# Turning the residual in groups of eight, taking rows of scales by transposes and writing the copy of the index keys at eviction in a float32 forward pass of two transformer blocks

## The chip, the cores and the metric

The kernel runs on one core of a Trainium2 chip. The metric is the time of one execution on the device, in microseconds (us); three runs were timed. The profile is of one further execution.

## What is computed

The program takes 256 tokens of 1024 features and sends them through two blocks. Everything is float32.

```python
def first_block(x, ...):
    x = x + 0.5 * _swiglu(_rmsnorm(x, n1_g), ffn1_w_in, ffn1_w_out)
    h = _rmsnorm(x, n2_g)
    qa, ka, va, qb, kb, vb, qi, ki, wi, ga, gb = split(h @ w_in)
    o_a = _mixer_a(qa, ka, va, rel_bias)
    o_b = _mixer_b(qb, kb, vb, qi, ki, wi)
    merged = sigmoid(ga) * (o_a @ w_branch_a) + sigmoid(gb) * (o_b @ w_branch_b)
    x = x + merged @ w_out
    x = x + 0.5 * _swiglu(_rmsnorm(x, n3_g), ffn2_w_in, ffn2_w_out)
    return _rmsnorm(x, nf_g)

def second_block(x, ...):
    for i in range(4):
        m = mixer[i % 3](rms_norm(h, norm_gains[i, 0]))
        h = h + rms_norm(m, norm_gains[i, 1])
        f = squared_relu_mlp(rms_norm(h, norm_gains[i, 2]), ...)
        h = h + rms_norm(f, norm_gains[i, 3])
    return h
```

The mixers of the second block are stick-breaking attention, a short convolution, gated linear attention (GLA), and stick-breaking attention again. In the first block `_mixer_b` scores keys with 8 index heads of 64 columns (`qi`) against one shared index key of 64 columns (`ki`), weighs them with 8 numbers (`wi`), and lets each query attend to its best 64 keys.

## The kernel before, in words

**Stages.** `stage_list` writes the program down as a list of stages, and each engine has a function for each kind: `bound` (add to the residual, normalize), `gated` and `squared` (the two kinds of feed-forward layer), `lin` (the wide projection of a mixer, with the mixer's own work woven into it), the mixers, `branch`, `turn`, `out`, `store`. Every engine runs its own queue in a fixed order; semaphores tie them together.

**Products.** A float32 number is split into two parts (hi and lo) of the type float32r. `split_mm` makes one product of a 128x128 block by up to 512 columns from three matmuls (hi by hi, hi by lo, lo by hi; L2111, L2112, L2113). Weights come from memory in parts of 1 MB, each of four panels of 512 columns; ScalarE writes the hi part (L690, L695), VectorE the lo part (L1279, L1282). In the `squared` layers the steps from the third on are done turned (`up_turned`): per block one matmul of 512 columns (L2200) and one of 256 (L2202).

**A job.** `counted_job(t, bank, parts)` makes 512 columns of a projection for one tile of 128 tokens: eight blocks (k = 0 to 7) of three matmuls. `first_jobs` runs the first four jobs of a `gated`, `squared` or `lin` stage: job 0 for tile 0, job 1 for tile 0, job 0 for tile 1, job 1 for tile 1. In a `lin` stage job j follows for both tiles, with the mixer's steps called in between its blocks (`ab_between` and its like). In the first mixer `job_width` cuts job 2 (its third projection, columns 1024 to 1535) to `SMALL` = 392 columns: 128 of `kb`, 64 of `ki`, the same 64 of `ki` again, 128 of `vb` and 8 of `wi`. The host puts `ki` twice into the weights, because two index heads share a 128-row tile and each needs the key in its own half.

**Evictions.** ScalarE's `evac(j, t)` (L814) scales a job's bank by the row's norm and writes it to `proj`, then signals. For job 2 of the first mixer GpSimd waits for that signal, and rotates the first 16 columns of all 20 heads of 64 columns in `proj` (L2033, L2036, L2037), the copy of the index key among them, tile 0 and then tile 1. TensorE's first `ab_turn` (L2430), in job 3 of tile 1 before block 4, waits for both tiles' rotation.

**Turning the residual.** The activations must stand with features on partitions. `turn_half(s, t, half)` transposes four 128x128 blocks of tile t (L2349), after a wait for that half of the row (`x_half`, counted up by VectorE's residual update, L1333 or L1337), and signals. ScalarE (L834) and VectorE (L1316) then write the hi and lo parts, half by half. There are 11 stages `first_jobs` that turn tile 1's halves in job 1 of tile 0, before blocks 4 and 6. Tile 0's halves are turned at the end of the stage ahead: in five `out` stages before blocks 2 and 4 (or 4 and 6) of the last output bank, and in five feed-forward layers between the rows of the tail of `down_tile` (the places in `x_at`). The very first turn of tile 0 stands alone: eight transposes in a row. Nine transposes of the identity follow it (`keep_clock`, L2105). The other 21 pairs have 6 or 12 matmuls between their two groups of four. Two `turn` stages turn another tensor (`arena`), half by half.

**Rows of scales.** Where the turned layout is used, the norm's scales are needed along a row. `rows_of_scales` (L2181), once in each of four `squared` stages, and the GLA mixer (L2803), once, multiply a column of `stat`, broadcast to 128 (or 96) columns, by the identity, for both tiles.

Of the kernel before, what the change touches and what calls it, by code (L numbers as in the profile page):

```python
# [15 lines left out]
P = 128  # L16
SEQ = 256
NT = SEQ // P
D = 1024
# [19 lines left out]
C_QB, C_QI, C_KB, C_KI, C_VB, C_WI = 0, 512, 1024, 1152, 1280, 1408  # L39
C_QA, C_KA, C_VA, C_GA, C_GB = 1536, 2048, 2560, 3072, 4096  # L40
PCOLS = 5120
C_SMALL, SMALL = C_KB, C_WI + 8 - C_KB
ROPE_HEADS = 20
TOPK = 64
SPAN = 384
# [224 lines left out]
def build(nc, x_in, w_parts, gains, first_in, const_in, suffix_in, bias_line, conv_w, gla_low, gla_up, gla_b, out):  # L270
    STAGES, TOTAL = stage_list()

    with ExitStack() as ctx:
# [233 lines left out]
        def job_width(mix, j):  # L507

            return SMALL if mix["kind"] == "mix_ab" and BANK * j == C_SMALL else BANK
# [165 lines left out]
        def _(act):  # L675
# [127 lines left out]
            def lin(s):  # L803
                jobs, part0 = 2 * s["doubles"], s["n_part"]
                mix = s["woven"]
                tight = s["woven_kind"] in ("mix_ab", "mix_sb", "mix_gla")

                def evac(j, t):

                    act.wait_ge(norm_ready, s["norms"])  # L810
                    act.wait_ge(job_done, s["n_job"] + nth_job(j, t))
                    bank = lin_bank(2 if tight and j > 2 else j, t)
                    width = job_width(mix, j)
                    ins = nc.scalar.activation(proj[:, t, j * BANK:j * BANK + width], ps[:, bank, 0:width], ACT.Copy,  # L814
                                               scale=stat[:, RS, ROW_NORM + t:ROW_NORM + t + 1])
                    ins.then_inc(lin_evac if t == NT - 1 else lin_first, 1)

                if mix["kind"] == "mix_gla":
                    act.wait_ge(low_gained, 1)
                    nc.scalar.activation(WLOW_HI, WLOW_RAW, ACT.Copy).then_inc(wlow_hi_ready, 1)  # L820
                    nc.scalar.activation(WUP, wup[:], ACT.Copy).then_inc(wup_hi_ready, 1)
                evac(0, 0)
                evac(1, 0)
                hi_to(part0 + 6)
                evac(0, 1)
                hi_to(part0 + 8)
                evac(1, 1)
                {"mix_ab": ab_lin, "mix_sb": sb_lin, "mix_conv": conv_lin, "mix_gla": gla_lin}[mix["kind"]](mix, part0, evac)
# [1268 lines left out]
        def _(pe):  # L2097
# [41 lines left out]
            def first_jobs(s, bank_of, parts_of):  # L2139

                turn = s["turns_here"]

                def tile0(k):
                    if k % 4 == 0:
                        turned(s, 0, k // 4)

                def tile1(k):
                    if k % 4 == 0:
                        turned(s, 1, k // 4)

                def turns_tile1(k):
                    if k in (4, 6):
                        turn_half(turn, 1, k // 2 - 2)

                if turn["add"] is None:
                    for half in range(2):
                        turn_half(turn, 0, half)
                    keep_clock(6, 9)
                counted_job(0, bank_of(0, 0), parts_of(0), tile0)
                counted_job(0, bank_of(1, 0), parts_of(1), turns_tile1)  # L2160
                counted_job(1, bank_of(0, 1), parts_of(0), tile1)
                counted_job(1, bank_of(1, 1), parts_of(1))

            def ffn(s, gated):
# [12 lines left out]
                def rows_of_scales():  # L2177

                    pe.wait_ge(norm_ready, s["norms"])
                    for t in range(NT):  # L2180
                        ins = nc.tensor.matmul(ps[:, 3, t * P:(t + 1) * P],  # L2181
                                               stat[:, RS, ROW_NORM + t:ROW_NORM + t + 1].to_broadcast([P, P]), ident,
                                               start=True, stop=True)
                    ins.then_inc(row_ps, 1)

                def up_turned(i, j, u):
# [114 lines left out]

                places = [(i, j, kk) for i in tail for j in range(downs) for kk in range(2)]
                turn_at = {places[1]: 0, places[3]: 1}
                x_at = {}
                if nxt is not None:
                    low, high = (4, 5) if nxt["final"] else (2, 3) if gated else (4, 6)
                    x_at = {places[low]: 0, places[high]: 1}

                def after_tile0(i, j, kk):
                    if not kind_turned and (i, j, kk) in turn_at:  # L2310
                        turn_hidden(iters - 1, turn_at[i, j, kk])

                def after_tile1(i, j, kk):
                    if (i, j, kk) in x_at:
                        turn_half(nxt, 0, x_at[i, j, kk])

                down_tile(0, tail, after_tile0)
                down_tile(1, tail, after_tile1)
# [169 lines left out]
            def ab_tail(s, mix, out):  # L2488
# [38 lines left out]
                def rows(t, c, ks):  # L2527
                    for k in ks:
                        n = n0 + 2 * c + k // 4
                        if t == 0 and k % 4 == 0:  # L2530
                            weights(n)
                        if c == 0 and k % 4 == 0:
                            turned(out, t, k // 4)
                        if c == 1 and k == 0:
                            turned(out, t, 1)
                        if (t, c) == (1, 1) and k in (2, 4):
                            turn_half(nxt, 0, k // 2 - 1)
                        ins = split_mm(ps[:, 2 * t + c, :], xhi[:, k, t * P:(t + 1) * P], xlo[:, k, t * P:(t + 1) * P],
                                       n, k % 4, k == 0, k == KT - 1)
                        if t == 1 and k == 3:  # L2540
                            ins.then_inc(w_used, 1)
                        if k == KT - 1:
                            ins.then_inc(acc_ready, 1)
# [135 lines left out]
            def sb_out(s, mix):  # L2679

                n0, nxt = s["n_part"], s["turn_next"]

                def rows(t, c, ks):
                    for k in ks:
                        n = n0 + 2 * c + k // 4
                        if t == 0 and k % 4 == 0:
                            weights(n)
                        if (t, c) == (0, 0) and k % 2 == 0:
                            pe.wait_ge(xlo_ready, 4 * mix["n_xt"] + k // 2 + 1)
                        if (t, c) == (1, 1) and k in (4, 6):  # L2690
                            turn_half(nxt, 0, k // 2 - 2)
                        ins = split_mm(ps[:, 2 * t + c, :], xhi[:, k, t * P:(t + 1) * P], xlo[:, k, t * P:(t + 1) * P],
                                       n, k % 4, k == 0, k == KT - 1)
                        if t == 1 and k == 3:
                            ins.then_inc(w_used, 1)
                        if k == KT - 1:
                            ins.then_inc(acc_ready, 1)

                rows(0, 0, [0])
                sb_scores(mix, 7)  # L2700
                sb_values(mix, 3)
                rows(1, 0, [0])
                pe.wait_ge(lin_evac, mix["n_lin"])
                sb_sums(mix, 4)
                rows(0, 0, [1])
                rows(1, 0, [1])
                sb_sums(mix, 5)
                rows(0, 0, [2])
                rows(1, 0, [2])
                rows(0, 0, [3])  # L2710
                sb_values(mix, 4)
                sb_sums(mix, 6)
                rows(0, 1, [0, 1])
                sb_values(mix, 5)
                rows(1, 0, [3])
                sb_sums(mix, 7)
                rows(0, 1, [2, 3])
                sb_values(mix, 6)
                rows(0, 0, [4, 5])
                sb_values(mix, 7)  # L2720
                rows(0, 1, [4, 5])
                rows(1, 0, [4])
                rows(0, 0, [6, 7])
                rows(0, 1, [6, 7])
                rows(1, 0, [5, 6, 7])
                rows(1, 1, range(KT))
# [35 lines left out]
            def conv_out(s, mix):  # L2762
# [3 lines left out]
                def rows(t, c, ks):  # L2766
                    for k in ks:
# [2 lines left out]
                            weights(n)  # L2770
                        if (t, c) == (0, 0) and k % 2 == 0:
                            pe.wait_ge(xlo_ready, 4 * mix["n_xt"] + k // 2 + 1)
                        if (t, c) == (1, 1) and k in (2, 4):
                            turn_half(nxt, 0, k // 2 - 1)
                        ins = split_mm(ps[:, 2 * t + c, :], xhi[:, k, t * P:(t + 1) * P], xlo[:, k, t * P:(t + 1) * P],
                                       n, k % 4, k == 0, k == KT - 1)
                        if t == 1 and k == 3:
# [17 lines left out]
            def gla_low(s):  # L2795
# [4 lines left out]
                                     xs[:, k, :, :].rearrange("p h n -> p (h n)"), start=(k == 0), stop=(k == KT - 1))  # L2800
                pe.wait_ge(norm_ready, s["norms"])
                for t in range(NT):
                    ins = nc.tensor.matmul(ps[0:96, 1, t * P:(t + 1) * P],  # L2803
                                           stat[:, RS, ROW_NORM + t:ROW_NORM + t + 1].to_broadcast([P, 96]), ident,
                                           start=True, stop=True)
                ins.then_inc(low_ready, 1)

            def gla_gates():
# [116 lines left out]
            def gla_out(s, mix):  # L2925
# [3 lines left out]
                def rows(t, c, ks):  # L2929
                    for k in ks:  # L2930
# [4 lines left out]
                            turned(s, t, k // 4)  # L2935
                        if (t, c) == (0, 1) and k == 4:
                            turned(s, 0, 1)
                        if (t, c) == (1, 1) and k in (2, 4):
                            turn_half(nxt, 0, k // 2 - 1)
                        ins = split_mm(ps[:, 2 * t + c, :], xhi[:, k, t * P:(t + 1) * P], xlo[:, k, t * P:(t + 1) * P],  # L2940
                                       n, k % 4, k == 0, k == KT - 1)
                        if t == 1 and k == 3:
# [112 lines left out]
```

## Time and profile before

| | |
|---|---|
| median of three runs | 1742.85 us (1742.76 to 1743.29) |
| the profiled execution's own time | 1742.8 us |
| its span, first to last instruction | 1740.7 us |
| TensorE matmuls | 1725.8 us busy (99%), 8569 instructions |
| TensorE weight loads | 1425.7 us busy (82%) |
| VectorE | 1184.8 us (68%) |
| ScalarE | 1041.0 us (60%) |
| GpSimd | 145.8 us (8%) |
| moved from memory | 308.05 MB, 178 GB/s |

The chain of waits that ended last lies on TensorE. Matmuls are pipelined: a record's duration runs from its start to its end and overlaps the next one's, so what a matmul costs in a row of them is the time from its start to the next one's start.

### The profile page before, as it was taken

How to read it: one execution, taken by the hardware profiler on the slowest of the kernel's cores; microseconds unless marked ns; L12 is line 12 of the kernel's file. 1: busy time of each engine (PE TensorE's matmuls, PEld its weight loads, DVE VectorE, ACT ScalarE, POOL GpSimd, SP SyncE). 2: the span in 40 equal slices, each digit the busy share in tenths (PEclk: the TensorE clock that was granted, in tenths of full speed). 3: DMA queues.
4: the chain of work that ended last, by engine and by line, in shares of the span. 5: the costliest groups of instructions: out<-in, count | busy, mean ns of one | idle time of the engine just before them, and what ended most of it. 6: DMA issues, size and time to landing. Idle time of an engine off the chain costs nothing. (4 is left out here: it accounts for less than half of the span.)

```text
span 1740.7 us, 22543 instructions
## 1 busy us (share of the span) xinstructions
PE 1725.8 (99%) x8569; PEld 1425.7 (82%) x8569; DVE 1184.8 (68%) x1677; ACT 1041.0 (60%) x1653; POOL 145.8 (8%) x121
## 2 busy tenths in 40 slices
PE   8999999999999999999999999999999999999998
PEld 7888887788888877888888888887888888778887
DVE  6756567677666777766577766588776657777664
ACT  7755567757565766644475644477664447666542
POOL 0000011200000010211000111002021100102110
PEclk9999999999999999999999999999999999999999
DMA  8555454255554533555444555453455555326552
GB/s 322 200 183 196 154 210 146 97 194 197 190 194 157 218 121 122 205 187 184 186 185 170 213 186 190 170 205 146 157 203 185 184 186 187 129 114 216 186 191 73
DMA packets 44987, 310.55 MB, mean 178 GB/s; under 512 B 5232, under 2 KB 5616, under 8 KB 8400
## 3 DMA queue, kind: packets, MB, share of 16 engines
q1 hardware_dynamic: 44464, 307.96, 48.4%
q8 instruction: 68, 1.11, 0.3%
q0 software_dynamic: 272, 1.05, 0.2%
q14 instruction: 39, 0.32, 0.1%
q10 hardware_dynamic: 144, 0.11, 0.0%
HBM read 308.05 MB, written 1.05 MB: 178 GB/s over the span
## 5 line engine op out<-in xcount | busy, mean ns | idle before, releaser
L1282 DVE SCALAR_TENSOR_TENSOR wlo<-raw,first,whi 128x512 fp32r<-128x512 f32 x704 | 501.9, 775 | 120.3 <-ACT whi L695 119.8
L695 ACT ACTIVATE whi<-raw,first 128x512 fp32r<-128x512 f32 x704 | 449.6, 714 | 100.7 <-PE ps L2113 85.8
L2111 PE MATMUL ps<-whi,xs 128*128 128x512 f32 (+1 forms) x1184 | 475.9, 402 | 1.7 <-DVE wlo L1282 1.6
L2113 PE MATMUL ps<-whi,xs 128*128 128x512 f32 (+1 forms) x1184 | 461.8, 390 | 0.0
L2112 PE MATMUL ps<-wlo,xs 128*128 128x512 f32 (+1 forms) x1184 | 460.7, 389 | 0.0
L1279 DVE TENSOR_TENSOR wlo<-raw,whi 128x2048 fp32r<-128x2048 f32 x110 | 251.5, 2307 | 68.1 <-ACT whi L690 68.1
L2111 PE MATMUL ps<-whi,hhi 128*128 128x512 f32 x720 | 282.9, 393 | 0.4 <-DVE hlo L1410 0.4
L2113 PE MATMUL ps<-whi,hlo 128*128 128x512 f32 x720 | 280.8, 390 | 0.0
L2112 PE MATMUL ps<-wlo,hhi 128*128 128x512 f32 x720 | 280.5, 390 | 0.0
L2200 PE MATMUL ps<-xs,whi 128*128 128x512 f32 x768 | 273.4, 400 | 0.0
L2111 PEld LDWEIGHTS ps<-whi,xs 128*128 128x128 f32 x1184 | 222.4, 188 | 49.3 <-issue 4.1
L2113 PEld LDWEIGHTS ps<-whi,xs 128*128 128x128 f32 x1184 | 222.2, 188 | 47.2
L2112 PEld LDWEIGHTS ps<-wlo,xs 128*128 128x128 f32 x1184 | 222.8, 188 | 40.4
L690 ACT ACTIVATE whi<-raw 128x2048 fp32r<-128x2048 f32 x110 | 209.6, 1912 | 72.8 <-PE ps L2113 63.8
L2202 PE MATMUL ps<-xs,wlo 128*128 128x256 f32 x768 | 215.7, 281 | 0.0
L2200 PEld LDWEIGHTS ps<-xs,whi 128*128 128x128 f32 x768 | 144.3, 188 | 35.1
L2111 PEld LDWEIGHTS ps<-whi,hhi 128*128 128x128 f32 x720 | 135.2, 188 | 29.2 <-DVE hlo L1410 0.8
L2113 PEld LDWEIGHTS ps<-whi,hlo 128*128 128x128 f32 x720 | 135.1, 188 | 29.2
L2112 PEld LDWEIGHTS ps<-wlo,hhi 128*128 128x128 f32 x720 | 135.3, 188 | 27.1
L2202 PEld LDWEIGHTS ps<-xs,wlo 128*128 128x128 f32 x768 | 145.1, 189 | 0.8
L753 ACT ACTIVATE arena<-ps 128x512 f32<-128x512 f32 x48 | 28.7, 598 | 150.0 <-PE ps L2202 150.0
L1428 DVE TENSOR_TENSOR arena<-ps,arena 128x512 f32<-128x512 f32 x48 | 33.1, 691 | 113.8 <-ACT arena L753 113.8
(235 smaller groups left out, 1319.6 us busy)
## 6 DMA issues: line engine op xcount, KB each, us to landing
raw<-in_w_parts SPq DMA_DIRECT2D x285, 1024.0 KB, 4.8
gain<-in_gains SPq DMA_DIRECT2D x10, 512.0 KB, 6.3
x<-in_x SPq DMA_DIRECT2D x2, 512.0 KB, 6.6
raw<-in_w_parts SPq DMA_DIRECT2D x2, 512.0 KB, 6.1
arena<-in_bias_line POOLq DMA_DIRECT2D x1, 1024.0 KB, 11.6
out<-x SPq DMA_DIRECT2D x4, 256.0 KB, 2.0
const<-in_const_in SPq DMA_DIRECT2D x1, 288.0 KB, 13.4
wup<-in_gla_up SPq DMA_DIRECT2D x1, 192.0 KB, 12.4
```

Source lines behind the costliest of these rows:

```text
L690: nc.scalar.activation(whi[n % HIS][:], raw[n % LOS][:], ACT.Copy).then_inc(hi_ready, 1)
L695: nc.scalar.activation(whi[n % HIS][:, cols], raw[n % LOS][:, cols], ACT.Copy, scale=gcol[:, COLUMNS[n] + kk:COLUMNS[n] + kk + 1]).then_in ...
L753: nc.scalar.activation(LOWER[u], turned_banks(u, 1), ACT.Copy).then_inc(tcopy_ready, 1)
L1279: nc.vector.tensor_tensor(lo[:], whole[:], hi[:].bitcast(F32), ALU.subtract).then_inc(lo_ready, 1)
L1282: nc.vector.scalar_tensor_tensor(out=lo[:, cols], in0=whole[:, cols], scalar=gcol[:, COLUMNS[n] + kk:COLUMNS[n] + kk + 1], in1=hi[:, cols] ...
L1428: nc.vector.tensor_tensor(LOWER[u], turned_banks(u, 0), LOWER[u], ALU.add).then_inc(tsum_ready, 1)
L2111: nc.tensor.matmul(out_ap, a_hi, wh, start=first, stop=False)
L2112: nc.tensor.matmul(out_ap, a_hi, wl, start=False, stop=False)
L2113: return nc.tensor.matmul(out_ap, a_lo, wh, start=False, stop=last)
L2200: nc.tensor.matmul(ps[:, 4 + m, :], whi[n % HIS][:, cols], xs[:, k, :, :].rearrange("p h n -> p (h n)"), start=(k == 0), stop=False)
L2202: ins = nc.tensor.matmul(ps[:, 4 + m, 0:SEQ], wlo[n % LOS][:, cols], xhi[:, k, :], start=False, stop=(k == KT - 1))
```

## The change

Four things are changed. (1) In the 21 places where a tile's two halves were turned in two groups of four, both halves are turned in one group of eight: in `first_jobs` before block 4; in the tail of a feed-forward layer at the place where the first half was turned; in the `out` stages before block 3 (before: 2 and 4), or in the stick-breaking mixers before block 5 (before: 4 and 6). The waits and signals of each half stay in `turn_half`. (2) The rows of scales are made by `transpose` in place of `matmul`. (3) Job 2 of the first mixer has 328 columns in place of 392: `ki` is once in its weights. (4) Its eviction is three ACTIVATEs of 192, 64 and 136 columns in place of one of 392; the second reads the index key again and writes its copy.

```diff
@@ -39,7 +39,7 @@
 C_QB, C_QI, C_KB, C_KI, C_VB, C_WI = 0, 512, 1024, 1152, 1280, 1408
 C_QA, C_KA, C_VA, C_GA, C_GB = 1536, 2048, 2560, 3072, 4096
 PCOLS = 5120
-C_SMALL, SMALL = C_KB, C_WI + 8 - C_KB
+C_SMALL, SMALL = C_KB, 128 + 64 + 128 + 8
 ROPE_HEADS = 20
 TOPK = 64
 SPAN = 384
@@ -810,9 +810,13 @@
                     act.wait_ge(norm_ready, s["norms"])
                     act.wait_ge(job_done, s["n_job"] + nth_job(j, t))
                     bank = lin_bank(2 if tight and j > 2 else j, t)
-                    width = job_width(mix, j)
-                    ins = nc.scalar.activation(proj[:, t, j * BANK:j * BANK + width], ps[:, bank, 0:width], ACT.Copy,
-                                               scale=stat[:, RS, ROW_NORM + t:ROW_NORM + t + 1])
+                    if job_width(mix, j) == SMALL:
+                        pieces = ((C_KB, 0, 192), (C_KI + 64, 128, 64), (C_VB, 192, 136))
+                    else:
+                        pieces = ((j * BANK, 0, BANK),)
+                    for column, at, width in pieces:
+                        ins = nc.scalar.activation(proj[:, t, column:column + width], ps[:, bank, at:at + width], ACT.Copy,
+                                                   scale=stat[:, RS, ROW_NORM + t:ROW_NORM + t + 1])
                     ins.then_inc(lin_evac if t == NT - 1 else lin_first, 1)
 
                 if mix["kind"] == "mix_gla":
@@ -2149,8 +2153,9 @@
                         turned(s, 1, k // 4)
 
                 def turns_tile1(k):
-                    if k in (4, 6):
-                        turn_half(turn, 1, k // 2 - 2)
+                    if k == 4:
+                        for half in range(2):
+                            turn_half(turn, 1, half)
 
                 if turn["add"] is None:
                     for half in range(2):
@@ -2178,9 +2183,8 @@
 
                     pe.wait_ge(norm_ready, s["norms"])
                     for t in range(NT):
-                        ins = nc.tensor.matmul(ps[:, 3, t * P:(t + 1) * P],
-                                               stat[:, RS, ROW_NORM + t:ROW_NORM + t + 1].to_broadcast([P, P]), ident,
-                                               start=True, stop=True)
+                        ins = nc.tensor.transpose(ps[:, 3, t * P:(t + 1) * P],
+                                                  stat[:, RS, ROW_NORM + t:ROW_NORM + t + 1].to_broadcast([P, P]), ident)
                     ins.then_inc(row_ps, 1)
 
                 def up_turned(i, j, u):
@@ -2301,18 +2305,19 @@
 
                 places = [(i, j, kk) for i in tail for j in range(downs) for kk in range(2)]
                 turn_at = {places[1]: 0, places[3]: 1}
-                x_at = {}
+                x_at = None
                 if nxt is not None:
-                    low, high = (4, 5) if nxt["final"] else (2, 3) if gated else (4, 6)
-                    x_at = {places[low]: 0, places[high]: 1}
+                    low = 4 if nxt["final"] else 2 if gated else 4
+                    x_at = places[low]
 
                 def after_tile0(i, j, kk):
                     if not kind_turned and (i, j, kk) in turn_at:
                         turn_hidden(iters - 1, turn_at[i, j, kk])
 
                 def after_tile1(i, j, kk):
-                    if (i, j, kk) in x_at:
-                        turn_half(nxt, 0, x_at[i, j, kk])
+                    if (i, j, kk) == x_at:
+                        for half in range(2):
+                            turn_half(nxt, 0, half)
 
                 down_tile(0, tail, after_tile0)
                 down_tile(1, tail, after_tile1)
@@ -2533,8 +2538,9 @@
                             turned(out, t, k // 4)
                         if c == 1 and k == 0:
                             turned(out, t, 1)
-                        if (t, c) == (1, 1) and k in (2, 4):
-                            turn_half(nxt, 0, k // 2 - 1)
+                        if (t, c) == (1, 1) and k == 3:
+                            for half in range(2):
+                                turn_half(nxt, 0, half)
                         ins = split_mm(ps[:, 2 * t + c, :], xhi[:, k, t * P:(t + 1) * P], xlo[:, k, t * P:(t + 1) * P],
                                        n, k % 4, k == 0, k == KT - 1)
                         if t == 1 and k == 3:
@@ -2687,8 +2693,9 @@
                             weights(n)
                         if (t, c) == (0, 0) and k % 2 == 0:
                             pe.wait_ge(xlo_ready, 4 * mix["n_xt"] + k // 2 + 1)
-                        if (t, c) == (1, 1) and k in (4, 6):
-                            turn_half(nxt, 0, k // 2 - 2)
+                        if (t, c) == (1, 1) and k == 5:
+                            for half in range(2):
+                                turn_half(nxt, 0, half)
                         ins = split_mm(ps[:, 2 * t + c, :], xhi[:, k, t * P:(t + 1) * P], xlo[:, k, t * P:(t + 1) * P],
                                        n, k % 4, k == 0, k == KT - 1)
                         if t == 1 and k == 3:
...
@@ -2800,9 +2808,8 @@
                                      xs[:, k, :, :].rearrange("p h n -> p (h n)"), start=(k == 0), stop=(k == KT - 1))
                 pe.wait_ge(norm_ready, s["norms"])
                 for t in range(NT):
-                    ins = nc.tensor.matmul(ps[0:96, 1, t * P:(t + 1) * P],
-                                           stat[:, RS, ROW_NORM + t:ROW_NORM + t + 1].to_broadcast([P, 96]), ident,
-                                           start=True, stop=True)
+                    ins = nc.tensor.transpose(ps[0:96, 1, t * P:(t + 1) * P],
+                                              stat[:, RS, ROW_NORM + t:ROW_NORM + t + 1].to_broadcast([P, 96]), ident)
                 ins.then_inc(low_ready, 1)
 
             def gla_gates():
...
@@ -3011,7 +3019,7 @@
     qa, ka, va, qb, kb, vb, qi, ki, wi, ga, gb = np.split(
         w, [512, 1024, 1536, 2048, 2176, 2304, 2816, 2880, 2888, 3912], axis=1)
     qb = qb.reshape(D, 2, 4, 64).transpose(0, 2, 1, 3).reshape(D, 512)
-    w_mix = np.concatenate([qb, qi, kb, ki, ki, vb, wi, np.zeros((D, C_QA - C_WI - 8), w.dtype),
+    w_mix = np.concatenate([qb, qi, kb, ki, vb, wi, np.zeros((D, BANK - SMALL), w.dtype),
                             qa, ka, va, ga, gb], axis=1)
     w_b = w_branch_b[0].reshape(2, 4, 64, D).transpose(1, 0, 2, 3).reshape(512, D)
 
```

The hunks left out repeat those shown: the `out` stages of the convolution and of GLA as that of the first mixer (before block 3).

TensorE, around the turn of tile 0 at the end of the first mixer's output (the last output bank; x is the residual, xs the split activations, whi and wlo the split weights). Before:

```order
L2113 MATMUL ps<-whi,xs 128x512
L2349 MATMUL ps<-first,x 128x128 x4
L2111 MATMUL ps<-whi,xs 128x512
L2112 MATMUL ps<-wlo,xs 128x512
L2113 MATMUL ps<-whi,xs 128x512
L2111 MATMUL ps<-whi,xs 128x512
L2112 MATMUL ps<-wlo,xs 128x512
L2113 MATMUL ps<-whi,xs 128x512
L2349 MATMUL ps<-first,x 128x128 x4
L2111 MATMUL ps<-whi,xs 128x512
```

Now:

```order
L2115 MATMUL ps<-whi,xs 128x512
L2116 MATMUL ps<-wlo,xs 128x512
L2117 MATMUL ps<-whi,xs 128x512
L2354 MATMUL ps<-first,x 128x128 x8
L2115 MATMUL ps<-whi,xs 128x512
L2116 MATMUL ps<-wlo,xs 128x512
L2117 MATMUL ps<-whi,xs 128x512
```

The first group of four moved three matmuls back and the second three matmuls ahead, and they meet.

ScalarE, around the evictions of job 2 of the first mixer (raw and whi are weights on their way to the hi part). Before:

```order
L695 ACTIVATE whi<-raw_54,first 128x512
L814 ACTIVATE proj<-ps,stat 128x392
L695 ACTIVATE whi<-raw_54,first 128x512 x3
L695 ACTIVATE whi<-raw_49,first 128x512 x3
L814 ACTIVATE proj<-ps,stat 128x392
L695 ACTIVATE whi<-raw_49,first 128x512
```

Now:

```order
L695 ACTIVATE whi<-raw_54,first 128x512
L818 ACTIVATE proj<-ps,stat 128x192
L818 ACTIVATE proj<-ps,stat 128x64
L818 ACTIVATE proj<-ps,stat 128x136
L695 ACTIVATE whi<-raw_54,first 128x512 x3
L695 ACTIVATE whi<-raw_49,first 128x512 x3
L818 ACTIVATE proj<-ps,stat 128x192
L818 ACTIVATE proj<-ps,stat 128x64
L818 ACTIVATE proj<-ps,stat 128x136
L695 ACTIVATE whi<-raw_49,first 128x512
```

Each eviction became three instructions in the same place of ScalarE's queue; nothing passes them.

## Rows read from the trace of the kernel before

**Rows 1.** The page: busy us, share of the span and instructions of each engine.

```profile
PE 1725.8 (99%) x8569; PEld 1425.7 (82%) x8569; DVE 1184.8 (68%) x1677; ACT 1041.0 (60%) x1653; POOL 145.8 (8%) x121
```

**Rows 2.** Waits of TensorE: who waited for whom, us in total, times, longest.

```profile
PE ps L2111 <- DVE wlo L1282: 1.6, 3, 0.6
...
PE ps L2349 <- DVE arena L1915: 0.7, 1, 0.7
```

**Rows 3.** Timeline of TensorE, a residual pair: start, duration, line, operation, tiles, shape, count.

```profile
192.38 0.39 PE L2113 MATMUL ps<-whi,hlo 128*128 128x512 f32 x1
192.61 0.60 PE L2349 MATMUL ps<-first,x 128*128 128x128 f32 x4
...
194.43 0.60 PE L2349 MATMUL ps<-first,x 128*128 128x128 f32 x4
...
196.26 0.39 PE L2111 MATMUL ps<-whi,hhi 128*128 128x512 f32 x1
...
205.56 0.39 PE L2113 MATMUL ps<-whi,xs 128*128 128x512 f32 x1
```

**Rows 4.** Timeline of TensorE: a group of eight, three matmuls, a group of four.

```profile
246.14 0.39 PE L2113 MATMUL ps<-whi,xs 128*128 128x512 f32 x1
246.37 1.03 PE L2430 MATMUL ps<-first,proj 128*128 128x128 f32 x8
...
247.94 0.60 PE L2430 MATMUL ps<-first,proj 128*128 128x128 f32 x4
...
250.22 0.39 PE L2113 MATMUL ps<-whi,xs 128*128 128x512 f32 x1
```

**Rows 5.** Timeline of TensorE: around two groups of four (L2743), three matmuls between them.

```profile
939.30 0.39 PE L2113 MATMUL ps<-whi,xs 128*128 128x512 f32 x1
...
942.95 0.39 PE L2113 MATMUL ps<-whi,xs 128*128 128x512 f32 x1
```

**Rows 6.** Timeline of TensorE: a row of scales, into the turned stream.

```profile
710.80 0.61 PE L2181 MATMUL ps<-first,stat 128*128 128x128 f32 x4
...
711.48 0.28 PE L2202 MATMUL ps<-xs,wlo 128*128 128x256 f32 x1
711.60 0.39 PE L2200 MATMUL ps<-xs,whi 128*128 128x512 f32 x1
```

**Rows 7.** Timeline of TensorE: a group of two transposes.

```profile
182.29 0.38 PE L2225 MATMUL ps<-first,arena 128*128 128x128 f32 x2
...
182.74 0.40 PE L2112 MATMUL ps<-wlo,hhi 128*128 128x512 f32 x1
```

**Rows 8.** Timeline of TensorE: GLA's row of scales.

```profile
1167.38 0.60 PE L2803 MATMUL ps<-first,stat 128*96 128x128 f32 x4
```

**Rows 9.** Timeline of TensorE: first of 48 matmuls of 392 columns, what follows.

```profile
220.31 0.34 PE L2111 MATMUL ps<-whi,xs 128*128 128x392 f32 x1
...
228.83 0.40 PE L2111 MATMUL ps<-whi,xs 128*128 128x512 f32 x1
```

**Rows 10.** Timeline of ScalarE, eviction of 392 columns and the next instruction.

```profile
224.93 0.57 ACT L814 ACTIVATE proj<-ps,stat 128x392 f32<-128x392 f32 x1
225.40 0.72 ACT L695 ACTIVATE whi<-raw,first 128x512 fp32r<-128x512 f32 x1
```

**Rows 11.** Timeline of GpSimd, the last step of tile 1's rotation.

```profile
233.22 1.20 POOL L2037 TENSOR_TENSOR proj<-arena 128x320 f32<-128x320 f32 x1
```

**Rows 12.** Timeline of TensorE, the first turn that waits for the rotation.

```profile
237.04 0.60 PE L2430 MATMUL ps<-first,proj 128*128 128x128 f32 x4
```

**Rows 13.** Timeline of VectorE, then TensorE: the latest residual update, and its turn.

```profile
1247.91 1.42 DVE L1337 SCALAR_TENSOR_TENSOR x<-arena,stat,x 128x512 f32<-128x512 f32 x2
...
1249.46 0.60 PE L2349 MATMUL ps<-first,x 128*128 128x128 f32 x4
```

**Rows 14.** Line 2105, transposes at the start: duration ns min/median/max, first and last start.

```profile
L2105 PE MATMUL ps<-first x9: 272/418/418, 6.6 to 8.1; 128*128 128x128 f32 x9
```

**Rows 15.** A window: busy us of PE, PEld, DVE, ACT, POOL; PEclk; DMA; GB/s.

```profile
716.90:718.20 1.30, 1.30 (x15) 1.30 (x13) 0.04 (x1) 0.67 (x2) 0.90 (x1) 1.00 0.00 0
```

More of the change, by code:

```diff
@@ L2772, in rows @@
                             pe.wait_ge(xlo_ready, 4 * mix["n_xt"] + k // 2 + 1)
-                        if (t, c) == (1, 1) and k in (2, 4):
-                            turn_half(nxt, 0, k // 2 - 1)
+                        if (t, c) == (1, 1) and k == 3:
+                            for half in range(2):
+                                turn_half(nxt, 0, half)
                         ins = split_mm(ps[:, 2 * t + c, :], xhi[:, k, t * P:(t + 1) * P], xlo[:, k, t * P:(t + 1) * P],
@@ L2937, in rows @@
                             turned(s, 0, 1)
-                        if (t, c) == (1, 1) and k in (2, 4):
-                            turn_half(nxt, 0, k // 2 - 1)
+                        if (t, c) == (1, 1) and k == 3:
+                            for half in range(2):
+                                turn_half(nxt, 0, half)
                         ins = split_mm(ps[:, 2 * t + c, :], xhi[:, k, t * P:(t + 1) * P], xlo[:, k, t * P:(t + 1) * P],
```

## The prediction

> **What bounds the kernel now.** I read the page first: TensorE is busy 99% of the span, no other engine over 68% [rows 1]. The chain of waits that ended last lies on TensorE too. Then I read TensorE's own waits, to see whether "busy" hides anything. In the whole span it waits three times for weights that are split panel by panel, 1.6 us together, and otherwise a few times for under 1 us each, the longest 0.7 us for GLA's product that is to be turned [rows 2]. So almost every instruction taken off TensorE's queue comes off the end, and a new wait on it goes onto the end in full. Because matmuls overlap, I then read the timeline, where the distance between two starts is the price. Undisturbed, a matmul of 512 columns takes 0.227 us of the queue: 41 of them stand in a row from 196.26 to 205.56 [rows 3].
>
> I forecast against the profiled execution, 1742.8 us with a span of 1740.7; that is the median of the runs, 1742.85, to 0.05 us. What lies around the span, 2.1 us, isn't touched. About 0.2% of it, 3.5 us, is what a measurement of this kernel can tell from no change; the limit on the fast side is 1739.4.
>
> **Term 1, groups of eight (21 places).** In a pair now, from the matmul before the first group to the first one back at the old pace are 196.26 - 192.38 = 3.88 us [rows 3]. In this stretch 13 matmuls start; at 0.227 they are 2.95 us, so the pair costs 0.93 us, 0.117 for each of 8 transposes. For a group of eight there is one row, of another line but of the same shape: eight, then three matmuls, then four takes 250.22 - 246.14 = 4.08 us with 12 matmuls, so 1.36 us for the transposes [rows 4]. Four, three matmuls, four takes 942.95 - 939.30 = 3.65 us with 12 matmuls, so 0.93 us [rows 5]. Four more transposes in the same group cost 0.43 us. Half a pair, a lone group of four, costs 0.47. A group of eight is then 0.47 + 0.43 = 0.90 in place of 0.93: **0.03 us** a place, 21 x 0.03 = **0.6 us**. Bounds: nothing, if eight cost what two fours do; and if the whole cost of going in and out of a group fell away, 0.93 - 8 x 0.108 = 0.07 a place, 1.4 us. I take 0.03, since it comes from the rows of that very shape.
>
> Does a group of eight wait for its second half? TensorE now asks for that half 4 transposes, 0.43 us, after the first, not 1.8 us or more after it. VectorE writes the halves 0.67 us apart. The tightest of the 21 places is after GLA's output: the update of both halves ends at 1247.91 + 1.42 = 1249.33, and the first group stood at 1249.46 [rows 13]. This group moves three matmuls back, to 1250.14, and asks for the second half at about 1250.6, 1.2 us after it is there. At the others the margin is larger, so the wait costs nothing. If the update came later than that, TensorE would stand with all its queue behind it. In five places, the `out` stages, the first half moves back by three matmuls, 0.7 us, and ScalarE's and VectorE's copies of it with it. Least time is left behind the stick-breaking mixers: the rest of the group, 0.9 us, and nine matmuls, 2.0 us, stand before the first use, 2.9 us for two copies of 512 columns, which is enough. The second half reaches them earlier everywhere; TensorE waits for neither today, and I book nothing for it.
>
> **Term 2, rows of scales (5 places).** `matmul` makes four records for two tiles, so each product of plain float32 is two passes. They cost 711.48 - 710.80 = 0.68 us from their start to the second matmul behind [rows 6]. Two transposes cost 182.74 - 182.29 = 0.45 us on the same measure [rows 7]. GLA's are four records too [rows 8]. Saved: 5 x 0.23, **1.1 us**. Bounds: nothing, if a transpose of a broadcast column also takes two passes; above, the 0.68 can't fall under the 0.45 of two records, so 1.1 is the upper end too. I take it, since transposes of the residual have one record each (four in a group of four blocks, [rows 3]). What waits for these rows (ScalarE's copy to SBUF) gets them 0.2 us earlier.
>
> **Term 3, 328 columns for 392 (48 matmuls).** The 48 take 228.83 - 220.31 = 8.52 us, 0.1775 each [rows 9]. From 512 to 392 columns the pace fell by 0.227 - 0.1775 = 0.049 us, 0.41 ns a column. 64 columns less are 0.026 us, x 48 = **1.3 us**. Is there a floor under 0.15 us, where the weight load would show? A matmul of 256 columns holds the queue 711.60 - 711.48 = 0.12 us [rows 6], so no. Bounds: nothing, with a floor at 0.1775, and 1.4 us if time went with columns alone (64/392 of 8.52).
>
> **The eviction in three pieces.** It is on ScalarE, and one of 392 columns takes 0.47 us of its queue [rows 10]. Two more pieces of fewer columns cost at most 2 x 0.47 = 0.94 us a tile; more likely 0.3, since most of the time goes with the columns, which are as many as before. Behind it stand weights for job 3, which TensorE wants only at 228.83, and GpSimd's rotation. That is the path to look at: tile 1's rotation ends at 233.22 + 1.20 = 234.42 [rows 11] and TensorE turns its result at 237.04 [rows 12]. Now TensorE is there 1.3 us earlier, at 235.7, and the rotation ends at 234.7 (at the bound 235.4). Margin 1.0 us (0.3): nothing is lost.
>
> **Sum.** 0.6 + 1.1 + 1.3 = 3.0 us. 1742.8 - 3.0 = **1739.8 us**, 0.17% faster, just inside what reads as no change.
>
> **A rule against this change.** The change makes the runs of transposes longer and puts the clock at stake. What the trace shows: nine transposes at the start (after eight others) begin at 418 ns each, the lower level of 1.2 GHz, and end at 272 ns, the upper one, with nothing but transposes before [rows 14]; in the window with twelve in a row the granted clock is 1.00 [rows 15]. The Trainium skill ("TensorE: Matmul & The Clock Gate", Part 4, PE-mode transpose) says that a transpose doesn't count as TensorE being busy in the way a matmul does, and that the full clock doesn't engage for it. By that rule groups of eight could lose the clock and the time come out as in rival D; the trace disagrees so far.
>
> **Rivals.**
>
> (A) Transposes gain less. Eight cost what two fours do, or a wait takes up some of it: the rotation later than 235.7, or the few waits of TensorE that now stand [rows 2] grow because whoever ends them isn't paced by TensorE. The 0.7 us wait for `arena` would take in what was saved just ahead of it. For it: the margin of 1.0 us is the one small margin I found. Against: the engines ahead are themselves released by TensorE and shift with it. Losing 0.6 to 1.6 us gives 1740.4 to 1741.4.
>
> (B) More is gained: the entry to a group falls away (1.4 us in place of 0.6), and time goes with columns (1.4): 1742.8 - 1.4 - 1.1 - 1.4 = 1738.9.
>
> (C) The second half is late (slower). Each group of eight stands in TensorE's queue until VectorE's update of that half. It decides only where the update ends over 1.2 us later than in [rows 13]; to end over 0.2% slower, the 21 places must lose 3.0 + 3.5 = 6.5 us, 0.31 us each beyond their margins. With 0.4 us each, 8.4 us: 1748.2.
>
> (D) The clock falls after groups of eight (slower). If no more than the group itself ran at the lower level, at twice its 0.90 us, the 21 places would cost 18.9 us more: 1742.8 - 3.0 + 18.9 = 1758.7. Against it are [rows 14, 15]. This is what the Trainium skill's sentence named above would come to.
>
> (E) The change doesn't do what it says: a transpose of a broadcast column is two passes and 328 columns run at 392's pace. Then 0.6 us are left: 1742.2.
>
> **How the numbers follow.** Forecast (1739.4 to 1740.3) 0.58; A 0.18; B 0.14; C 0.03; D 0.03; E 0.04. The range runs from B's end, 1739.0, to A's, 1741.4. Faster by over 0.2% is B and the lower edge of the forecast, 0.2; slower is C and D, 0.06; the rest, 0.74, is no change.
>
> **What would show it.** Right: only groups of eight for x at L2354; two records in place of four for each pair of rows of scales; the 48 matmuls from first to what follows at about 7.2 us; TensorE's waits as they are now; the rotation done before its turn. Wrong: a wait of L2354 for x, a wait of the first `ab_turn` for GpSimd, a granted clock under 1.00 behind a group of eight, or a stretch from before a group of eight to the old pace that costs 0.93 us or more.

## The result, and the profile after

The changed kernel takes **1738.47 us** (median of 11 runs, 1738.25 to 1739.08); the kernel before took 1742.96 in 11 runs beside it (a median too; one of these runs took 6117 us and doesn't move it). The ratio is 0.9974, with a 95% interval of 0.9967 to 0.9982: faster by 0.26%, 4.5 us. The profiled execution took 1738.38 us, with a span of 1736.3 in place of 1740.7. The forecast was 1739.8, and the low end of its range 1739.0. The sign of the change was as forecast, its size one and a half times the forecast.

The page of the changed kernel (the busy times as in [rows 1]):

```profile
PE 1722.1 (99%) x8559; PEld 1424.2 (82%) x8559; DVE 1183.9 (68%) x1677; ACT 1040.2 (60%) x1657; POOL 144.4 (8%) x121
```

TensorE has ten records fewer, two at each of five rows of scales. It is still the bound. Some of its waits in the changed kernel, to be read beside [rows 2]:

```profile
PE ps L2115 <- DVE wlo L1286: 0.9, 2, 0.6
PE ps L2354 <- DVE arena L1919: 0.7, 1, 0.7
PE ps L2820 <- DVE hlo L1927: 0.3, 1, 0.3
```

There is no wait of L2354 for x, and none for GpSimd. The waits for weights fell from 1.6 us to 0.9. One wait is gone that the kernel before has, for the last hidden split of the second gated layer, at 557 us:

```profile
PE ps L2111 <- DVE hlo L1410: 0.4, 1, 0.4
```

The timeline of TensorE in the changed kernel, at the place of [rows 3]: the matmul before the group of eight, the group, the first matmul at the old pace.

```profile
192.20 0.39 PE L2117 MATMUL ps<-whi,hlo 128*128 128x512 f32 x1
192.43 1.03 PE L2354 MATMUL ps<-first,x 128*128 128x128 f32 x8
...
194.69 0.39 PE L2115 MATMUL ps<-whi,hhi 128*128 128x512 f32 x1
```

From 192.20 to 194.69 are 2.49 us with 7 matmuls, 1.59; the group of eight costs 0.90 where the pair cost 0.93. Measured so at all 21 places, a group of eight costs 0.893 to 0.927 us, a pair before 0.933 to 0.966; the sum fell by 0.85 us.

The same for a row of scales (beside [rows 6, 7]), then two rows from further on in the same stretch:

```profile
708.54 0.38 PE L2186 MATMUL ps<-first,stat 128*128 128x128 f32 x2
...
708.99 0.28 PE L2206 MATMUL ps<-xs,wlo 128*128 128x256 f32 x1
...
711.88 0.39 PE L2204 MATMUL ps<-xs,whi 128*128 128x512 f32 x1
...
712.92 0.39 PE L2204 MATMUL ps<-xs,whi 128*128 128x512 f32 x1
```

To the second matmul it is 0.45 us, as forecast. The last two rows hold the surprise: three pairs of a 512- and a 256-column matmul take 1.04 us, 0.347 a pair. In the kernel before the same stretch repeats a pattern of three pairs, from start to start 233 + 117 ns, 241 + 120 and 236 + 113: 1.06 us, 0.353 a pair. That is the slow rhythm of what follows; read over four pairs it comes out as 0.352.

The third projection, beside [rows 9]:

```profile
220.06 0.31 PE L2115 MATMUL ps<-whi,xs 128*128 128x328 f32 x1
...
227.21 0.39 PE L2115 MATMUL ps<-whi,xs 128*128 128x512 f32 x1
```

48 matmuls in 7.15 us, 0.149 each; and the stream behind them is at its pace at once, where before the next ten matmuls took up to 236 ns each. ScalarE's eviction in the changed kernel, beside [rows 10], and the end of the rotation and its turn, beside [rows 11, 12]:

```profile
224.63 0.87 ACT L818 ACTIVATE proj<-ps,stat 128x192 f32<-128x192 f32 x3
225.39 0.73 ACT L695 ACTIVATE whi<-raw,first 128x512 fp32r<-128x512 f32 x1
...
232.93 1.21 POOL L2041 TENSOR_TENSOR proj<-arena 128x320 f32<-128x320 f32 x1
...
235.38 0.60 PE L2435 MATMUL ps<-first,proj 128*128 128x128 f32 x4
```

The three pieces hold the queue 0.76 us in place of 0.47. The rotation ends at 234.14 and is asked for at 235.38: 1.24 us to spare.

Following the same weight matmul through both traces, the changed kernel is ahead by the following, and the steps add up:

| stretch | step, us |
|---|---|
| 21 groups of eight | 0.85 |
| four rows of scales in the squared layers, 0.366 each | 1.46 |
| 48 matmuls of 328 columns, with what follows them | 1.41 |
| GLA's stretch, row of scales and the wait behind it | 0.15 |
| first waits for weights, up to 16 us | 0.13 |
| the last hidden split of the second gated layer, at 557 us | 0.35 |
| small steps | 0.10 |
| sum | 4.45 |

### The profile page after: what moved, and what is told of

It is laid out like the page before. It is cut to its first block and busy times, and to the rows that moved or that the text cites. A ratio compares the mean times of both kernels' runs of the same rounds, so it can differ in the third digit from the quotient of the medians.

```text
span 1736.3 us, 22527 instructions
## 1 busy us (share of the span) xinstructions
PE 1722.1 (99%) x8559; PEld 1424.2 (82%) x8559; DVE 1183.9 (68%) x1677; ACT 1040.2 (60%) x1657; POOL 144.4 (8%) x121
```

## The experiments

Each was timed in turns with the kernel before. How far one kernel is ahead of another is read as in the table above, from the two traces.

**One part alone: groups of eight** (of the diff, all `turn_half` hunks). 

> Groups of eight alone. Theory (the three parts add up on TensorE's queue): the 21 places cost 893 to 927 ns each as in the changed kernel, in place of 933 to 966, so 0.85 us less in all, and TensorE's waits are as before. Rival (the parts need each other, or a wait for weights is what vanished): the sum is off by 0.3 us or more, and the 0.39 us wait for the last hidden split of the second gated layer goes away with this part alone.

Measured: 1741.43 us against 1742.73, ratio 0.9992 (0.9983 to 1.0001), 1.3 us less. The interval just includes no change, so what follows rests on the traces, where this kernel is 1.7 us ahead at the end. The groups cost what they cost in the changed kernel, 0.78 us less in all. But 0.42 us more came at GLA's low-rank product, where TensorE's wait for VectorE's split (0.2 us in the kernel before) is gone, 0.49 us over the whole of that stretch, and 0.19 us at 557 us. The rival holds in part: groups of eight bring more than their own time. ScalarE in the kernel before, its copy of the second half of tile 1 and the eight panels of weights ahead of that split:

```profile
1153.45 0.60 ACT L834 ACTIVATE xs<-ps 128x512 fp32r<-128x512 f32 x1 [1.23 <-PE ps L2349]
...
1163.55 5.01 ACT L695 ACTIVATE whi<-raw,first 128x512 fp32r<-128x512 f32 x8
```

With groups of eight, both copies of that tile and the first four of these panels:

```profile
1150.69 1.09 ACT L834 ACTIVATE xs<-ps 128x512 fp32r<-128x512 f32 x2 [4.37 <-PE ps L2351]
...
1161.42 2.57 ACT L695 ACTIVATE whi<-raw,first 128x512 fp32r<-128x512 f32 x4
```

The second copy ended at 1154.05 and now ends at 1151.78, 2.3 us sooner, and the panels begin 2.1 us sooner, while TensorE is only 0.94 us ahead. Before, ScalarE stood 1.23 us for the second half (the bracket in the first row); now it does both copies in one go, and so comes sooner to whatever stands behind in its queue.

**One part alone: rows of scales** (L2181 and L2803 by `transpose`). 

> Rows of scales by transposes alone. Theory (two records fewer, and the turned stream behind them runs in a faster rhythm, 346.7 ns a pair in place of 352): 0.37 us at each of four squared stages and 0.15 in GLA, 1.6 us in all. Rival (the price of two records only, as predicted): 0.23 us at each, 1.1 us.

Measured: 1741.40 us, ratio 0.9992 (0.9983 to 1.0001), 1.3 us less; again the interval just includes no change, and the trace, 1.4 us ahead at the end, carries the reading. In the squared layers the four steps are 0.37 us each, as the theory has it: 0.23 of the two records, 0.10 of the faster rhythm in the 16 pairs behind them, and 0.04 in the first matmuls behind the last turned pairs of that stretch. In GLA 0.24 us were gained ahead of the low-rank product and 0.28 lost at it, the wait there having grown:

```profile
PE ps L2811 <- DVE hlo L1923: 0.5, 1, 0.5
```

So GLA gave nothing where the theory had 0.15 us, and the rival's 1.1 us missed the rhythm.

**One part alone: 328 columns.** 

> 328 columns for 392 and the eviction in three pieces alone. Theory: 48 matmuls at 0.149 us in place of 0.1775, 1.4 us less. Rival (part of the 1.4 us belongs to the groups of eight ahead of it): 1.26 us as predicted.

Measured: 1741.11 us, ratio 0.9990 (0.9982 to 0.9999), 1.6 us less. The step over the 48 matmuls is 1.41 us as in the changed kernel; the wait at 557 us was gone here too, 0.32 us.

**The pieces alone** (392 columns, the key twice in the weights; the first and the deciding line, the loop over the pieces is that of the change):

```diff
-                    ins = nc.scalar.activation(proj[:, t, j * BANK:j * BANK + width], ps[:, bank, 0:width], ACT.Copy, ...)
+                        pieces = ((C_KB, 0, 192), (C_KI + 64, 128, 64), (C_VB, 256, 136))
```

> The eviction in three pieces alone, with 392 columns and the key twice in the weights. Theory: ScalarE's queue has some 0.3 us more for each of two tiles and nobody waits for it: no change of the time, within 0.1 us; the rotation on GpSimd ends up to 0.3 us later. Rival (the rotation's margin is used up): a wait of the first turn for GpSimd.

Measured: 1742.57 us, ratio 0.9999 (0.9990 to 1.0009). No wait for GpSimd, and none behind the evictions. But this kernel is the same as the one before up to 225 us, and its trace is not: TensorE waits 0.30 us for a hidden split at 186 us, where the kernel before doesn't wait, and at 187 us it is behind by 0.21 us; at 558 us, where the kernel before waits and this one doesn't, it is ahead by 0.21.

**The kernel before again.** 

> The kernel before once more, for a second profile. Theory (the 0.39 us wait for the last hidden split of the second gated layer, and how long the first three waits for weights take, depend on how fast a transfer lands and differ between executions): the stretch from 545 to 558 us is shorter or longer by 0.1 us or more than in the first profile, while the stretches with groups of four and the 48 matmuls repeat to 0.01 us. Rival (the waits belong to the program): they repeat too.

Measured: 1742.91 us. The rival holds for these waits: at 187 us the two traces of this kernel differ by 0.001 us, the wait at 557 us is 0.43 in place of 0.39, and at the end they differ by 0.1 us. Two executions are few, but in them these waits go with the program. What does differ is the start: the nine transposes of L2105, 418 ns and at the end 272 in [rows 14], are all at 421 ns here.

**The kernel before with a tail.**

```diff
+            for i in range(4):
+                nc.scalar.activation(proj[:, 0, 64 * i:64 * i + 64], const[:, 0:64], ACT.Copy)
```

> The kernel before with four small copies of ScalarE at the very end of its program, which nothing waits for. Theory (how the first weights and the splits in the gated layers fall depends on the program as a whole, its length or its place in memory, and shifts between kernels that are identical up to there): the time at 187 us is off by 0.1 us or more from the kernel before, and the wait at 556 us differs, though nothing ahead of them was changed. Rival (only instructions ahead of a wait move it): all repeats to 0.05 us up to the end.

Measured: 1743.00 us, ratio 1.0001 (0.9992 to 1.0010). From 9.7 us on it is 0.68 us behind the kernel before. Most of that is no wait: the first three matmuls of its first product last 767, 628 and 544 ns in place of 468, 397 and 389. The next wait for weights, 0.39 us in the kernel before, is gone, and at 16 us the two are level; at 187 us it is off by 0.02 us, less than the theory said. The wait at 557 us is 0.26 in place of 0.39. So the first waits and this one do move with nothing changed ahead of them, but the 0.2 to 0.3 us at 187 us of the pieces kernel did not come back. What moves them stays open; with one trace of this kernel, the slow matmuls at the start may belong to the execution and not to the program.

**Four records again, all transposes** (`for t in range(NT)` around both transposes became `for t in (0, 1, 0, 1)`). 

> The changed kernel with each row of scales transposed twice, so that a group has four records again, all of them transposes. Theory (what a group of four leaves behind, the slow rhythm of 352 ns a pair in the turned stream, goes with the number of records): each of the four squared stages takes 0.37 us more than in the changed kernel, as long as before; with GLA 1.6 to 1.7 us in all. Rival (the slow rhythm comes from plain float32 matmuls): the stream keeps 346.7 ns a pair and each place costs 0.22 us, 1.1 us in all.

Measured: 1739.98 us against 1738.47 for the changed kernel in its own runs (ratio to before 0.9982, 0.9973 to 0.9991), 1.5 us more. It fell behind the changed kernel by 0.36 to 0.38 us in each squared layer. The timeline of this kernel behind the group of four:

```profile
711.73 0.40 PE L2204 MATMUL ps<-xs,whi 128*128 128x512 f32 x1
...
713.14 0.40 PE L2204 MATMUL ps<-xs,whi 128*128 128x512 f32 x1
```

Four pairs in 1.41 us, 0.352 each: the slow rhythm is back, without a plain float32 matmul in the group. The theory holds here: it is the group in front of the stream, and not the kind of its records, that brings the slow rhythm. It is no rule for every group. Behind the groups of twelve transposes the rhythm is the slow one in the kernel before, and in the changed kernel at three of four places; at the fourth, at 1280.7 us, the pairs take 350 and 343 ns in turn, 0.347 each. What decides this stays open. In GLA, with TensorE 0.24 us later at the low-rank product, the wait was gone and 0.53 us came back, so the 0.2 us that the theory booked there did not show.

**GLA's row by matmul again, in the changed kernel.** 

> The changed kernel with GLA's row of scales by matmul again, the only part undone. Theory (what is saved in front of GLA's low-rank product is waited for there, since VectorE's split comes after a stretch of ScalarE that isn't released by this row): the row costs 0.22 us more and the wait behind it falls from 0.28 us to nearly nothing, so the time changes by less than 0.15 us. Rival (ScalarE starts its copies by this row): 0.22 us slower.

Measured: 1738.53 us, ratio to before 0.9975 (0.9966 to 0.9985): the same as the changed kernel, as the theory has it. The trace shows it: 0.24 us behind the changed kernel in front of the low-rank product, then 0.51 us back at it, where the wait is gone, and 0.17 more by 1234 us. GLA's transposes buy nothing; a wait shown as 0.28 us cost more than that from start to start.

**Another order in the turned stream, in the changed kernel.** The rhythm led to this (arguments cut to `...` and to the number of columns):

```diff
                         for m in (2 * u, 2 * u + 1):
                             cols = ...
                             nc.tensor.matmul(ps[:, 4 + m, :], whi..., 512 columns)
+                        for m in (2 * u, 2 * u + 1):
+                            cols = ...
                             ins = nc.tensor.matmul(ps[:, 4 + m, 0:SEQ], wlo..., 256 columns)
```

> The changed kernel with the turned stream in another order: for each block the two matmuls of 512 columns, then the two of 256. Theory (the rhythm of 352 ns a pair is one of alternating 512 and 256, not of the columns): the pace falls to about 346.7 ns a pair, 5.3 ns x 640 pairs, up to 3.4 us less than the changed kernel. Rival (any mix of 512 and 256 has that rhythm): no change within 0.3 us.

Measured: **1734.38 us**, ratio to before 0.9949 (0.9937 to 0.9962), 4.1 us less than the changed kernel. Its timeline in a steady stretch:

```profile
735.90 0.62 PE L2204 MATMUL ps<-xs,whi 128*128 128x512 f32 x2
736.36 0.40 PE L2208 MATMUL ps<-xs,wlo 128*128 128x256 f32 x2
...
737.29 0.63 PE L2204 MATMUL ps<-xs,whi 128*128 128x512 f32 x2
```

Four pairs in 1.39 us, 0.3475 each. Over whole runs of 32 pairs, up to the start of what follows, the mean fell from 352.8 to 348.0 ns, short of the 346.7 of the theory. Over 640 pairs that is 3.1 us; with the matmuls behind each run it is 1.03 us in each squared layer, 4.1 in all. Another 0.37 us came in GLA, where the wait for the split is gone, and 0.5 to 0.6 us were lost in the first waits for weights.

**The mirrored order** (512, 256, 256, 512, but for the first and last block). 

> The changed kernel with the second pair of each block mirrored, 512, 256, 256, 512, except in the first and the last block. Theory: as for the other order, a pace nearer to 346.7 ns a pair, up to 2.5 us less. Rival: 352 ns a pair as before, no change within 0.3 us.

Measured: 1736.05 us, ratio 0.9959 (0.9946 to 0.9973), 2.4 us less than the changed kernel: 349.8 ns a pair over a run. The theory holds; the gain is smaller than the 4.1 us of the other order.

**Runs of four** (for two blocks four matmuls of 512 columns, then four of 256). 

> The changed kernel with the turned stream in runs of four: for two blocks the four matmuls of 512 columns, then the four of 256. Theory (each switch between the two widths costs some ns over the columns): from 348.5 ns a pair in the order of two down towards 346.7, 0.5 to 1.2 us less than with runs of two. Rival (the second block's weights are asked for before the first block's 256-column matmuls, and come too late in the first steps; or the rhythm is already as good as it gets): the same or slower than with runs of two.

Measured: 1736.43 us, ratio 0.9962 (0.9949 to 0.9976), 2.0 us slower than runs of two, with no wait in the turned stream: 350.0 ns a pair over a run. The theory, a price for each switch of width, fails; fewer switches ran slower. Which pattern is fast was found here by running it, and no run shows why.

**The best pieces together** (the order of two and two, GLA's row by matmul, and three pairs of groups of four in the convolution mixer made groups of eight). 

> The changed kernel with the turned stream in runs of two and two, GLA's row of scales by matmul, and three more pairs of groups of four in the convolution mixer made into groups of eight. Theory: the order's 4.1 us stand; three merged pairs give 0.04 us each, as the 21 did; GLA's row nothing: 4.1 to 4.4 us less than the changed kernel. Rival (the convolution's copies get their first half later and TensorE waits, or GLA's row costs its 0.22 us): 3.9 us less or worse, with a new wait in that mixer.

Measured: 1734.39 us, ratio 0.9952 (0.9939 to 0.9966), the same as with the order alone. The three merged pairs gave 0.08 us in all, without a new wait in that mixer; GLA's stretch 0.07. Both are below what the medians can tell.

## Why the prediction was off

**What bounds the kernel** was read rightly: all three parts came off TensorE's queue, and no engine took its place.

Of the 4.45 us in the trace, 1.45 are over the forecast: 0.54 in the squared layers' rows of scales, 0.48 in waits that moved, 0.25 in the groups, 0.1 in the 48 matmuls, the rest in small steps.

**Term 1** was mis-sized a little: 0.03 us a place was 0.041, 0.85 us in all for 0.6. The rows chosen were the right ones. Worked out in ns, [rows 3] and [rows 4, 5] give 933 for the pair and 463 + 427 = 890 for the group, 43 a place and 0.9 us in all; each figure rounded to 0.01 us made 0.03 of it. The margins were right: no wait for the second half.

The step "I book nothing for it" (the second half reaches ScalarE sooner) failed. TensorE doesn't wait for these copies, but ScalarE's queue stands behind them, and in GLA it ends in a split that TensorE did wait for. Groups alone gave 0.42 us there. The waits in [rows 2] were taken for fixed and priced only as a loss, in rival A; they had a gain side too. With all parts together less of it is left, since GLA's shorter row of scales brings TensorE to that split sooner (with that row by matmul again the wait is gone): 0.15 us in the whole stretch.

**Term 2** is the largest miss. The two records cost what was forecast, 0.45 us for 0.68. What failed is the upper bound, "the 0.68 can't fall under the 0.45 of two records, so 1.1 is the upper end too". The measure ended at the second matmul behind, and the stream went on at 353 ns a pair for 16 pairs; behind a group of two it ran at 347. That made 0.37 us of 0.23, 1.46 us in four places; the run with four transposes shows that it goes with the group, not with the kind of record. GLA's share, in turn, was no gain.

**Term 3** was 1.41 for 1.3: 0.149 us a matmul where 0.151 was worked out, and 0.04 us of slow matmuls behind the 392 columns that the term left out.

**The range** missed by 0.5 us. Its low end came from rival B, which let two terms grow but no wait shrink. 0.13 + 0.35 us of the change are such waits (first weights, last hidden split), and kernels that are alike ahead of them show that they move by 0.1 to 0.4 us. No row of the kernel before could have given these 0.48 us; without them the time would be 1738.95, still just outside, and without the 0.54 us in the squared layers 1739.0, the end of the range itself.

**The rivals.** A's loss and E didn't happen. The eviction's path had the margin it was given (1.24 us for 1.0), and its two more pieces cost 0.29 us for the 0.3 forecast. But a wait did grow as A has it: GLA's split, 0.2 us before, 0.3 in the changed kernel and 0.5 with the rows of scales alone. B: its figure for the columns, 1.4 us, is what came; the entry to a group did not fall away (0.04 us a place, not 0.07). C: no wait for x at any of the 21 places. D: behind the group of eight at 192.43 and the rows around it the granted clock is 1.00 in the changed kernel,

```profile
192.40:193.40 1.00, 1.00 (x10) 0.97 (x9) 0.00 (x0) 0.34 (x1) 0.00 (x0) 1.00 0.39 139
```

(a window, columns as in [rows 15]) and 0.999 over the span. In all 21 groups of eight a transpose starts 108 to 110 ns after the one before (three times 114 or 115), where at the start of the kernel, at the lower level of the clock, it is 213. The Trainium skill's sentence ("TensorE: Matmul & The Clock Gate", Part 4), that the full clock doesn't engage for transposes, does not show here: the transposes of [rows 14] reach the upper level with nothing but transposes before. In the changed kernel those nine stay at the lower level,

```profile
L2109 PE MATMUL ps<-first x9: 417/417/418, 6.6 to 8.3; 128*128 128x128 f32 x9
```

and the full pace is there from the second matmul behind them on. So when the clock rises differs from one trace to the next.

## What to carry to other kernels

When one engine is busy 99% of the span, price an edit from start to start, and go on until the stream is back at its old pace; a stream of unlike instructions can have more than one pace, and here the pace was worth as much as the change (4.1 us by order alone). Check a saved instruction against the next wait behind it: time saved in front of a wait on another engine is given back, and time that another engine gets its input sooner may be paid out at a wait far down. And a difference of a few tenths of a us in small waits may belong to the program as a whole; compare stretches, not spans.

## What the runs showed of the hardware

- The same 512- and 256-column matmuls run at 353 ns a pair (350, 361, 349 in turn) or at 347, by what preceded them: 353 behind a group of four, 347 behind a group of two, and behind a group of twelve 353 but for one place of the changed kernel, 347. In the order 512, 512, 256, 256 they run at 348. No row showed a wait in any of these rhythms.
- A group of eight transposes costs from 0.893 to 0.927 us in front of the same kind of stream. The difference lies in the matmuls behind it: at the cheap end one to three of them are slow, 229 ns and more for 227, at the dear end ten.
- Two executions of one kernel agree in every small wait behind 9 us to 0.04 us. The clock's rise at the start does not repeat: in one it comes within the nine transposes of L2105, in the other behind them. Four instructions at the end of another engine's program left the wait at 557 us 0.13 us shorter.
